# Attention scores of a head's two maps on separate halves of the array's rows

**Profiler page.** How to read it: one execution, slowest core, us unless ns; L and a number is a source line. 1 busy time by engine, 2 the same in 40 slices (tenths; PEclk the granted TensorE clock), 3 DMA queues, 4 the chain that set the end, 5 groups by cost and what they waited for, 6 DMA issues and landing times.

```text
span 2827.1 us, 58208 instructions
## 1 busy us (share of the span) xinstructions
PE 2671.5 (94%) x26080; PEld 1674.9 (59%) x26080; DVE 1167.9 (41%) x1938; ACT 625.7 (22%) x1182; POOL 169.7 (6%) x201
## 2 busy tenths in 40 slices
PE   6999998899999999999999999988999999999999
PEld 3546674466666666555545556644666666665555
DVE  2452716653636363111134527165545454522111
ACT  3111114332323232000021111153323232310000
POOL 0010000010101010000000100000101010100000
PEclk8999999999999999999999999999999999999999
DMA  6111130100000000121341111301010101012211
GB/s 260 46 48 60 45 110 17 38 25 26 26 25 26 25 26 26 60 97 60 132 158 45 49 60 45 119 1 45 18 32 19 32 19 32 19 34 66 97 60 67
DMA packets 40208, 155.13 MB, mean 55 GB/s; under 512 B 4992, under 2 KB 4992, under 8 KB 38944
## 3 DMA queue, kind: packets, MB, share of 16 engines
q1 hardware_dynamic: 35856, 131.09, 14.2%
q0 software_dynamic: 4112, 20.39, 1.9%
HBM read 144.64 MB, written 6.82 MB: 54 GB/s over the span
## 4 chain that ended last, share of the span: by engine, by line
PE 87%; DVE 7%; ACT 2%; issue 2%; DMA 1%; POOL 0%; DVEq 0%; PEld 0%; SPq 0%; ACTq 0%; POOLq 0%
PE ps L557 85%; DVE scr L1851 1%; DVE scr L1873 1%; PE ps L1008 1%; DVE scr L1864 1%; DVE scr L1996 1%; DMA ring<-in_w 0%; DVE scr L1863 0%; PE ps L842 0%; ACT scr L1580 0%; DMA cst<-in_cst 0%; PE ps L980 0%; DVE scr L1984 0%; DVE scr L1676 0%; PE ps L937 0%
## 5 line engine op out<-in xcount | busy, mean ns | idle before, releaser
L557 PE MATMUL ps<-h,ring 128*128 128x512 f32 (+1 forms) x4480 | 1264.5, 439 | 16.7 <-ACT h L1311 11.6
L557 PEld LDWEIGHTS ps<-h,ring 128*128 128x128 f32 x4480 | 694.9, 192 | 577.1 <-issue 571.4
L557 PE MATMUL ps<-scr 32*32 32x32 f32 (+9 forms) x17704 | 687.5, 224 | 57.2 <-issue 19.4
L557 PEld LDWEIGHTS ps<-scr 32*32 32x32 f32 (+5 forms) x17704 | 522.6, 121 | 217.1 <-issue 158.8
L2094 DVE SCALAR_TENSOR_TENSOR scr<-scr,ps 128x640 f32<-128x640 f32 x32 | 26.3, 822 | 325.6 <-PE ps L557 325.2
L557 PE MATMUL ps<-scr,ring 128*128 128x512 f32 (+1 forms) x512 | 143.6, 442 | 4.0 <-DVEq L2099 4.0
L557 PE MATMUL ps<-scr,cst 64*64 64x128 f32 (+2 forms) x544 | 117.4, 375 | 9.4 <-ACT scr L1515 9.4
L557 PEld LDWEIGHTS ps<-scr,ring 128*128 128x128 f32 x512 | 79.7, 195 | 67.7 <-issue 63.3
L1604 ACT ACTIVATE scr<-ps 128x640 f32<-128x640 f32 x32 | 22.5, 704 | 434.9 <-PE ps L557 434.9
L2012 DVE COPY_PREDICATED scr<-cst,ps 128x80 f32<-128x80 int32 x128 | 32.1, 251 | 165.5 <-PE ps L557 164.6
L1804 DVE RECIPROCAL scr<-scr 128x640 f32<-128x640 f32 x16 | 66.4, 4153 | 73.6 <-ACT scr L1373 73.6
(11 more groups left out here) (262 smaller groups left out, 2248.5 us busy)
## 6 DMA issues: line engine op xcount, KB each, us to landing
ring<-in_w SPq DMA_DIRECT2D x240, 512.0 KB, 3.5
x<-in_x SPq DMA_DIRECT2D x1, 2560.0 KB, 16.1
yc<-in_win POOLq DMA_DIRECT2D x2, 1280.0 KB, 9.0
x<-in_x POOLq DMA_DIRECT2D x1, 2560.0 KB, 11.1
out_y<-x POOLq DMA_DIRECT2D x8, 320.0 KB, 6.4
x<-out_y POOLq DMA_DIRECT2D x1, 2560.0 KB, 10.6
out_y<-x SPq DMA_DIRECT2D x8, 320.0 KB, 3.3
scr<-in_inv POOLq DMA_DIRECT2D x2, 1152.0 KB, 5.4
```

Of the source, the lines that this page charges most:

```text
L557: return nc.tensor.matmul(out, lhsT, rhs, start=start, stop=stop)
```

**Starting point.**

- median of three runs: 2829.08 us (2827.05 to 2830.64)
- the profiled execution: 2828.94 us, span 2827.1 us
- TensorE matmul busy: 2671.5 us, 94%
- VectorE busy: 1167.9 us, 41%
- ScalarE busy: 625.7 us, 22%
- attention of layer 0, 427 to 511 us: TensorE 67.22, VectorE 54.26, ScalarE 43.01 us busy, granted clock 0.94
- attention of layer 1, 1825 to 1909 us: TensorE 68.02, VectorE 54.81, ScalarE 42.87 us busy, granted clock 0.96
- maxima of a full unit, of a context unit: 1.49 us, 0.42 us (L1851)

**Computes.**

```python
def _diff_attention(q, k, v, lam):
    ...
    def block(qi):
        s = jnp.einsum('bqhmd,bkhmd->bhmqk', qi.astype(F32), kf) * scale
        pr = jax.nn.softmax(s, axis=-1)
        pd = pr[:, :, 0] - lam * pr[:, :, 1]
        return jnp.einsum('bhqk,bkhe->bqhe', pd, vf)
```

**Patch.** Each map's scores are computed with operands cut to the map's own 64 rows, and the matmuls of the two maps alternate. Map 1 starts at column 896 of the unit's 1536 PSUM columns instead of 640, so that matmuls which may run at the same time write different banks; a small matmul of map 0 and one of map 1 share a bank, and the second waits for the first (`s_tail`). The zeroing of the queries' other halves is dropped. VectorE waits for both maps, and its reduce and ScalarE's exponentials read at the new offset.

```diff
-                nc.gpsimd.memset(qb[0][64:128, :], 0.0).then_inc(q_zero, 1)
-                nc.gpsimd.memset(qb[1][0:64, :], 0.0).then_inc(q_zero, 1)
...
                     base = 1536 * (u % 2)
-                    for m in range(2):
-                        qq = tile(qb[m], hd_)[:, q * 128:(q + 1) * 128]
-                        if q < 4:
-                            kk = tile(kb, hd_)
-                            cut = 512 - (m * T) % 512
-                            mm(ps[:, base + m * T:base + m * T + cut], qq, kk[:, 0:cut], True, True)
-                            i = mm(ps[:, base + m * T + cut:base + (m + 1) * T], qq, kk[:, cut:T], True, True)
-                        else:
-                            i = mm(ps[:, base + m * P:base + (m + 1) * P], qq, kP[:, hd_ * P:(hd_ + 1) * P], True, True)
-                    i.then_inc(s_full, 1)
+                    (q0, q1), (k0, k1), (p0, p1) = ([a[64 * m:64 * m + 64] for m, a in enumerate(pair)] for pair in (
+                        [tile(qb[m], hd_)[:, q * 128:(q + 1) * 128] for m in range(2)], [tile(kb, hd_)] * 2, [kP[:, hd_ * P:(hd_ + 1) * P]] * 2))
+                    if q == 4:
+                        mm(ps[:, base:base + P], q0, p0, True, True).then_inc(s_full, 1)
+                        mm(ps[:, base + MAP1:base + MAP1 + P], q1, p1, True, True).then_inc(s_full1, 1)
+                        return
+
+                    mm(ps[:, base + 512:base + 640], q0, k0[:, 512:640], True, True).then_inc(s_tail, 1)
+                    mm(ps[:, base + 1024:base + 1536], q1, k1[:, 128:640], True, True)
+                    mm(ps[:, base:base + 512], q0, k0[:, 0:512], True, True).then_inc(s_full, 1)
+                    pe.wait_ge(s_tail, 4 * hd_ + q + 1)
+                    mm(ps[:, base + MAP1:base + 1024], q1, k1[:, 0:128], True, True).then_inc(s_full1, 1)
...
                     dve.wait_ge(s_full, u + 1)
-                    V.tensor_reduce(st[:, 0:2], t3(ps[:, 1536 * (u % 2):1536 * (u % 2) + 2 * w], w), AX.X, ALU.max, negate=True).then_inc(s_max, 1)
+                    dve.wait_ge(s_full1, u + 1)
+                    V.tensor_reduce(st[:, 0:2], t3(ps[:, 1536 * (u % 2):1536 * (u % 2) + 2 * MAP1], MAP1)[:, :, 0:w], AX.X, ALU.max, negate=True).then_inc(s_max, 1)
```

More of the change, by code:

```diff
@@ L408, in build @@
         rot_full, qk_done, v_done, kP_ready, rms_full, rms_rt = (signal(n) for n in ("rot_full", "qk_done", "v_done", "kP_ready", "rms_full", "rms_rt"))
-        q_zero = signal("q_zero")
+        MAP1 = 896
         rms_sq, zn_ready = signal("rms_sq"), signal("zn_ready")
+        s_full1, s_tail = signal("s_full1"), signal("s_tail")
         s_full, s_max, e_ready, pd_ready, pT2_full, pT2_read, pv_full, o_ready = (signal(n) for n in (
@@ L812, in _ @@
                 pe.wait_ge(cache_in, l * 32 + 32)
-                pe.wait_ge(q_zero, 2)
                 units = [(hd_, q) for hd_ in range(HEADS) for q in range(NT)]
@@ L1414, in exps @@
                         st = stat[:, 8 * (u % 2):8 * (u % 2) + 8]
-                        i = A_(eb[u % 2][:, m * T:m * T + w], ps[:, 1536 * (u % 2) + m * w:1536 * (u % 2) + (m + 1) * w], ACT.Exp,
+                        i = A_(eb[u % 2][:, m * T:m * T + w], ps[:, 1536 * (u % 2) + MAP1 * m:1536 * (u % 2) + MAP1 * m + w], ACT.Exp,
                                bias=st[:, m:m + 1], accum_out=st[:, 2 + m:3 + m])
```

**Estimate beforehand.** It took attention's path to alternate between VectorE and TensorE. Savings of 1.55 us a head, 12.4 us for eight heads, plus about 1 us per layer's first scores, about 14 us in sum, gave 2815 us, range 2805 to 2827.

**Effect.** The edit hardly moved the run time (-0.22%).

The changed kernel takes 2824.1 us (median of 22 runs, 2819.21 to 2834.99), the kernel before 2830.01 us on the same chips (22 runs): a ratio of 0.9978, 95% interval 0.9970 to 0.9985, so 4.2 to 8.5 us faster. The prediction was 2815 us, 14 us faster. The profiled execution of the changed kernel took 2828.04 us (span 2826.2 us), somewhat above its median.

The account below looks back on a forecast made before the run.

Parts of the forecast that it names:

- two of a head's five score groups lie on the path: Attention: two of each head's five score groups are on the chain of waits; the others hide behind VectorE.
- the overlap brings a unit's scores from 2.16 us to about 1.3 us: Attention scores: overlapping half-row matmuls apply a factor of 0.59 to a unit's 2.16 us, saving 0.85 us.
- this saves 0.7 us at one place and 0.85 us at the other: Per head: about 0.7 us ahead of the transposes, 0.85 us behind the values product; 1.55 us, 12.4 us for eight heads.
- the very first scores of a layer add about 1 us each: Start of each layer's attention: the very first scores save about 1 us more per layer.
- In sum about 14 us: Both attentions: 12.4 us from eight heads plus about 1 us per layer for the first scores.
- The clock: TensorE on the path, some 92 us: granted 0.83 instead of 0.95 costs 13 us; slower by over 0.2% had chance 0.07.
- the 2836 us given for it: Whole kernel's time if the granted clock falls to 0.83 and the stage behind attention might also start lower.
- the other stages stay as they were: Outside attention: the prediction's sum of about 14 us holds no term for other stages.

**Why the prediction was wrong.**

The main cause: the overlap works at its expected size, but the shorter scores leave TensorE idle longer while VectorE works, and TensorE's granted clock is halved (1.2 instead of 2.4 GHz) just before the stretch of each head in which TensorE is what the kernel waits for. Time at half clock in the two attentions rose from 23.8 to 47.7 us. With extra matmuls, whose results nothing reads, in the idle time it was 3.4 us and the kernel took 2813.93 us, 14.8 us less than the kernel before; with the same instructions and a sixteenth of their columns it was 54.7 us and 2831.88 us, 1.1 us more than the kernel before in that set of runs. So with those instructions in place the held clock is worth some 16 us. The change as made got 5.9 us.

- **That two of a head's five score groups lie on the path** (the chain of waits that sets the time; the others hide behind VectorE) was right. The chain after the change has the same two.
- **That the overlap brings a unit's scores from 2.16 us to about 1.3 us** was right. With the clock held by extra matmuls they took 1.28 us, and the values product with the next scores fell from 6.73 to 5.89 us. The size came from a ratio of other matmuls in the kernel before, 0.59, and 1.28 us is 0.59 of 2.16 us. With both maps on the same 64 rows, so that nothing overlaps, they took 2.42 us at full clock, against 1.35 us with the overlap (both as the union of their eight instructions' times, which gives 2.32 us for the kernel before): the halved rows alone bring nothing.
- **That this saves 0.7 us at one place and 0.85 us at the other, 1.55 us a head and 12.4 us in all,** was right for a head, and only at full clock. With extra matmuls on both sides, a head took 20.91 us without the change and 19.39 us with it, 1.52 us less. The sum over the heads was somewhat too high: the two attentions were 12.2 us shorter, and that includes the first scores of each layer, for which another 2 us had been forecast. From the start of the third head's path to the end of the attention, which holds two heads, 1.87 us were saved in each layer, not 3.1 us.
- **That the very first scores of a layer add about 1 us each** was right: the matmuls ahead of the first maxima took 2.39 instead of 3.33 us.
- **"In sum about 14 us" is the step that failed.** It took the saved time at the clock of before and put the lower clock at nothing. In the changed kernel the five transposes at the start of a head's path took 1.32 instead of 0.76 us, and the scores behind them 2.31 instead of 1.28 us: 1.59 us lost at half clock where 1.52 us was to be won. In layer 0 the second head took 20.78 us (from 457.87 to 478.65 us) after 20.69 us (461.00 to 481.69 us) before, no gain at all. What the change did get, 4.2 us in the attentions, lies ahead of the second head's path. Up to there the attentions were 2.0 and 4.6 us shorter; 0.9 us of each lies ahead of ScalarE's first exponentials, and in layer 1 the first head's path was at half clock before the change and not after it. From there to their ends they were 0.8 and 1.5 us longer.
- **The clock stood in the prediction as an unlikely way to a slower end.** It was read from one window of 20 us, priced evenly over the path at 13 us, and the 2836 us given for it hold another 8 us for which no row stood. The price was near what came: the attentions got 4.2 us where the clock held gave 12.2 us. But it is the ordinary course of this kernel: the clock was down at the path of seven of the eight heads, and it had been down at five of them before the change, so the kernel was near the edge. That the kernel ended faster at all, and within 2805 to 2827 us, owes something to luck, as the loss came out a little smaller than the gain.
- **Two things could lower the clock,** shorter work and work on half the rows. The first alone was enough: with all rows, but 512 of a unit's 1280 score columns left out, time at half clock rose to 40.8 us, and to 47.9 us with as many instructions as before, as much as in the changed kernel (47.7 us). The second shows where the columns stay at 1280 and both maps run on the same 64 rows without overlap: 143 us at half clock and 2874.85 us, although TensorE was busy 30.19 of the 32 us from 424 to 456 us. How much of the changed kernel's loss comes from its half rows is not separated.
- **That the other stages stay as they were** held only within some microseconds. The scans (the stage behind the attention, whose code is the same in all kernels here) took from 1148.8 to 1163.4 us, with 21.5 to 36.7 us of TensorE idle time that no releaser explains. The kernel with all rows and fewer score instructions ended 8.2 us above the kernel before although its attentions were 4.9 us shorter; with the number of instructions given back it ended 0.5 us below. Why the number matters was not found. For the changed kernel, 5.9 us more in the scans of its profiled execution may be part of the shortfall or a trait of that execution, since it ran 4 us above the median.

**What to carry to other kernels.**

Before shortening TensorE's work in a stretch where another engine is the limit in turn, look at the granted clock in windows of a few microseconds, not in the 40 slices of the profile's page: saved matmul time becomes idle time, and if the clock falls at the head of the next TensorE stretch, it costs what was saved there. So such a change should come with other work moved into the gap. Useful work was not tried; here matmuls whose results nobody reads brought 9 to 10 us for three added lines (2813.93 against 2824.1 us). In the kernel before the same kind of edit took 5.5 us off the attentions and nothing off the kernel (2828.18 us), so it has to be measured each time. When an experiment changes the number of instructions, give it a control with the same number and no work.

**What the runs showed of the hardware that was not expected.**

- A TensorE that is nearly always busy can stay at 1.2 GHz: with all score matmuls on the same 64 rows, one after the other, the granted clock was 0.50 from 424 to 456 us with TensorE busy 30.19 of 32 us, until matmuls on all rows came; with all rows it was 0.95 at 26.79 of 32 us. The Trainium skill puts the clock down to how busy TensorE was recently ("TensorE: Matmul & The Clock Gate", "What's actually happening"); in this run the time in which an instruction ran did not decide it, and the rows in use made a difference. It is no rule for every matmul on few rows: in the scans of the kernel before, the clock was 1.00 from 644 to 648 us, where TensorE ran only 151 matmul instructions on 32 rows and 8 on 64 rows. Many of them ran at the same time (151 of 194 ns in 1.9 us of busy time); whether that is the difference was not tested.
- Float32 matmuls on the two halves of the rows do overlap: a unit's 1280 columns took 1.28 us on the chain of waits where the same columns one after the other, on all rows, took 2.16 us: 0.59 of it. The Trainium skill describes such overlap of different row groups in "TensorE: Matmul & The Clock Gate", section "The mechanism"; the 0.59 is what it comes to here, with two instructions for each matmul and the matmuls of the two maps in turn.
- Extra matmuls that stood in the path for 1.99 us of each head made a head only 0.22 us longer where the clock was at full either way (20.91 against 20.69 us), and the changed kernel with them was 9 to 10 us faster for the clock that they kept.
